# Modulation chunks summed in column quarters, four at a time, with the turn moved to the end of the projections

**Profile.** The page is one execution under the profiler, slowest core; times in us unless marked ns, Lnnn a source line. Parts: engine busy times, 40 slices in busy tenths (PEclk is TensorE's granted clock), DMA queues, the critical chain, the costliest instruction groups (busy, mean ns, idle before and its releaser), DMA issues. The chain is left out here.

```text
span 3737.8 us, 43468 instructions
## 1 busy us (share of the span) xinstructions
PE 3577.4 (96%) x17834; PEld 2954.4 (79%) x17834; DVE 1981.6 (53%) x3055; ACT 1222.0 (33%) x1918; POOL 149.4 (4%) x212
## 2 busy tenths in 40 slices
PE   6999999999999999999999998998999999989999
PEld 4888778678887888787678886887788878877887
DVE  5555566666456645566663356665322366553233
ACT  2222334532233222334532233634222354442222
POOL 1110100001000100100000001000000000000000
PEclk7999999999999999999999998999999999999999
DMA  7664321145443644321243432211333222113332
GB/s 241 223 202 131 82 88 46 51 147 186 141 141 106 221 158 136 96 68 46 59 130 116 130 113 52 69 35 51 90 90 124 96 58 68 35 51 102 90 107 79
DMA packets 438042, 397.75 MB, mean 106 GB/s; under 512 B 53779, under 2 KB 390275, under 8 KB 437844
## 3 DMA queue, kind: packets, MB, share of 16 engines
q1 hardware_dynamic: 413028, 310.53, 27.4%
q0 software_dynamic: 24816, 84.45, 6.6%
HBM read 390.14 MB, written 4.78 MB: 106 GB/s over the span
## 5 line engine op out<-in xcount | busy, mean ns | idle before, releaser
L163 PE MATMUL m_ps<-m_h_high,ffn_w_high 128*128 128x512 f32 x2100 | 823.1, 392 | 0.7 <-DVE ffn_w_low L170 0.7
L165 PE MATMUL m_ps<-m_h_high,ffn_w_low 128*128 128x512 f32 x2100 | 818.7, 390 | 0.0
L164 PE MATMUL m_ps<-m_h_low,ffn_w_high 128*128 128x512 f32 x2100 | 818.3, 390 | 0.0
L163 PEld LDWEIGHTS m_ps<-m_h_high,ffn_w_high 128*128 128x128 f32 x2100 | 395.8, 188 | 82.9 <-issue 0.9
L165 PEld LDWEIGHTS m_ps<-m_h_high,ffn_w_low 128*128 128x128 f32 x2100 | 394.9, 188 | 83.3
L164 PEld LDWEIGHTS m_ps<-m_h_low,ffn_w_high 128*128 128x128 f32 x2100 | 395.8, 188 | 81.4
L953 ACT ACTIVATE ffn_sil<-m_ps 128x512 f32<-128x512 f32 x132 | 79.1, 599 | 1136.6 <-PE m_ps L165 1136.6
L163 PE MATMUL m_ps<-ffn_w_high,ffn_hid_high 128*128 128x512 f32 x1056 | 412.3, 390 | 0.0
L165 PE MATMUL m_ps<-ffn_w_high,ffn_hid_low 128*128 128x512 f32 x1056 | 411.6, 390 | 0.0
L164 PE MATMUL m_ps<-ffn_w_low,ffn_hid_high 128*128 128x512 f32 x1056 | 411.4, 390 | 0.0
L993 DVE TENSOR_TENSOR ffn_hid<-ffn_sil,m_ps 128x512 f32<-128x512 f32 x110 | 75.6, 687 | 557.4 <-ACT ffn_sil L953 557.4
(11 more groups left out here) (478 smaller groups left out, 5555.2 us busy)
## 6 DMA issues: line engine op xcount, KB each, us to landing
m_raw<-in_ffn_w SPq DMA_DIRECT2D x176, 512.0 KB, 4.8
ffn_rows<-in_ada_w POOLq DMA_DIRECT2D x128, 512.0 KB, 5.0
ffn_rows<-in_ffn_w SPq DMA_DIRECT2D x88, 512.0 KB, 3.5
m_raw<-in_w_in SPq DMA_DIRECT2D x32, 1024.0 KB, 5.2
m_raw<-in_ffn_w_gate SPq DMA_DIRECT2D x44, 512.0 KB, 3.7
m_raw<-in_ffn_w_up SPq DMA_DIRECT2D x44, 512.0 KB, 4.8
ffn_rows<-in_ffn_w_down SPq DMA_DIRECT2D x44, 512.0 KB, 3.3
m_raw<-in_w_out SPq DMA_DIRECT2D x24, 512.0 KB, 4.8
```

The lines of the kernel that those rows point to most:

```text
L163: pe.matmul(out, sh, mh, start=first, stop=False, skip_group_check=True)
L164: pe.matmul(out, sh, ml, start=False, stop=False, skip_group_check=True)
L165: return pe.matmul(out, sl, mh, start=False, stop=last, skip_group_check=True)
```

**Old kernel.**

| what | value |
|---|---|
| time, median of 3 | 3750.51 us |
| profiled execution | 3739.64 us, span 3737.8 us |
| PE busy | 3577.4 us (96%) |
| DVE busy | 1981.6 us (53%) |
| ACT busy | 1222.0 us (33%) |
| PE granted clock, 60 to 80 us / 80 to 312 us | 0.86 / 1.00 |
| PE busy from 80 to 312 us (first FFN's projections) | 231.30 of 232.00 us |
| DVE idle before the weighted sums until `ada_w` pieces landed | 114.2 us, 37 times |
| 160 turns of 128x128 float32 (L2583) | 24.9 us busy |

**Reference program.**

```python
for l in range(DEPTH):                                   # DEPTH = 2
    mod = (silu(c) @ ada_w[l] + ada_b[l]).reshape(Bn, 3, 3, 1024)   # ada_w[l]: 1024 x 9216
    shift, scale, gate = mod[:, :, 0, None], mod[:, :, 1, None], mod[:, :, 2, None]
    h = x * (1 + scale[:, 0]) + shift[:, 0]
    y = (silu(h @ w1) * (h @ w3)) @ w2                   # 1024 -> 2816 -> 1024
    x = layer_norm(ALPHA * x + 0.5 * (1 + gate[:, 0]) * y, g, b)
    ...                                                  # mixer with [:, 1], second FFN with [:, 2]
```

**Patch.** Chunks are taken in groups of up to four. For a group TensorE does one product per chunk, with 32 columns of ones as the stationary operand and the part's 512 columns moving, each into its own 32 partitions of bank 7 (`sums_pe`). VectorE copies the bank to SBUF two steps later (`sums_dve`), TensorE turns the copy in four squares into bank 6 (`columns_pe`), and two steps later VectorE picks one column of each square per chunk (`columns_dve`). VectorE's copies stand in front of the weighted sums of their step. Six parts instead of three are kept, five of them in tiles of `hid` that are written later, for which the wait for the bias tape's store moves to f = 2. The sums are spread over 14 steps instead of 15, the finish moves from step 18 to 20, the turn into rows from behind projection 18 to behind projection 21, and the copy of the rows from step 20 to behind the loop.

```diff
--- before.py
+++ after.py
@@ -349,8 +349,8 @@
             low(DT - 1)
 
 
-ADA_SIGNALS = " ada0_landed ada1_landed ada_mac ada_partial ada_column mod_chain mod_ready mod_turned mod_copied mod_stored"
-ADA_K, ADA_PARTS = 2, 3
+ADA_SIGNALS = " ada0_landed ada1_landed ada_mac ada_column ada_copied ada_turned ada_placed mod_chain mod_ready mod_turned mod_copied mod_stored"
+ADA_K, ADA_PARTS, ADA_SIDE = 2, 6, 4
 
 
 class Ada:
@@ -369,10 +369,10 @@
     def sum(self, dve, S, n):
 
         chunk, k = n // (DT // ADA_K), ADA_K * (n % (DT // ADA_K))
-        part = self.part[:, chunk % ADA_PARTS, :]
+        part = self.parts[chunk % ADA_PARTS]
         dve.wait_ge([S.ada0_landed, S.ada1_landed][n % 2], 16 * (n // 2 + 1))
         if k == 0 and chunk >= ADA_PARTS:
-            dve.wait_ge(S.ada_column, chunk - ADA_PARTS + 1)
+            dve.wait_ge(S.ada_column, (chunk - ADA_PARTS) // ADA_SIDE + 1)
         for j in range(ADA_K):
             if k + j == 0:
                 dve.tensor_scalar(part, self.slots[:, n % 2, j, :], self.M.ccol[:, 0:1], None, ALU.mult).then_inc(S.ada_mac, 1)
@@ -381,14 +381,43 @@
                 dve.scalar_tensor_tensor(out=part, in0=self.slots[:, n % 2, j, :], scalar=self.M.ccol[:, k + j:k + j + 1],
                                          in1=part, op0=ALU.mult, op1=ALU.add).then_inc(S.ada_mac, 1)
 
-    def columns_pe(self, pe, S, chunk):
-
-        l, c = self.columns[chunk]
-        pe.wait_ge(S.ada_mac, DT * (chunk + 1))
+    def group(self, g):
+        return range(ADA_SIDE * g, min(ADA_SIDE * (g + 1), len(self.columns)))
+
+    def sums_pe(self, pe, S, g):
+
+        pe.wait_ge(S.ada_mac, DT * (self.group(g)[-1] + 1))
+        if g:
+            pe.wait_ge(S.ada_copied, g)
+        for t, chunk in enumerate(self.group(g)):
+            mm = pe.matmul(self.M.ps[32 * t:32 * (t + 1), 7, :], self.M.ones[:, 0:32], self.parts[chunk % ADA_PARTS], start=True, stop=True)
+        mm.then_inc(S.ada_column, 1)
+
+    def sums_dve(self, dve, S, g):
+
+        n = 32 * len(self.group(g))
+        dve.wait_ge(S.ada_column, g + 1)
+        if g:
+            dve.wait_ge(S.ada_turned, g)
+        dve.tensor_copy(self.sums[0:n, :], self.M.ps[0:n, 7, :]).then_inc(S.ada_copied, 1)
+
+    def columns_pe(self, pe, S, g):
+
+        n = 32 * len(self.group(g))
+        pe.wait_ge(S.ada_copied, g + 1)
+        if g:
+            pe.wait_ge(S.ada_placed, self.group(g)[0])
         for q in range(T // P):
-            mm = pe.matmul(self.M.ps[:, 7, 4 * c + q:4 * c + q + 1], self.part[:, chunk % ADA_PARTS, q * P:(q + 1) * P],
-                           self.M.ones[:, 0:1], start=True, stop=True)
-        mm.then_inc(S.ada_column, 1)
+            mm = pe.transpose(self.M.ps[:, 6, q * P:q * P + n], self.sums[0:n, q * P:(q + 1) * P], self.M.ident[0:n, 0:n])
+        mm.then_inc(S.ada_turned, 1)
+
+    def columns_dve(self, dve, S, g):
+
+        dve.wait_ge(S.ada_turned, g + 1)
+        turned = self.M.ps[:, 6, :].rearrange("p (q n) -> p q n", n=P)
+        for t, chunk in enumerate(self.group(g)):
+            c = self.columns[chunk][1]
+            dve.tensor_copy(self.cols[:, 4 * c:4 * (c + 1)], turned[:, :, 32 * t]).then_inc(S.ada_placed, 1)
 
     def places(self):
 
@@ -402,9 +431,9 @@
 
         M = self.M
         link = chain(dve, S.mod_chain)
-        dve.wait_ge(S.ada_column, len(self.columns))
+        dve.wait_ge(S.ada_placed, len(self.columns))
         for part, l, s, at in self.places()[0]:
-            shift, scale, gate = (M.ps[:, 7, 24 * s + 8 * w:24 * s + 8 * (w + 1)] for w in range(3))
+            shift, scale, gate = (self.cols[:, 24 * s + 8 * w:24 * s + 8 * (w + 1)] for w in range(3))
             bias = [M.columns[:, l, 24 * s + 8 * w:24 * s + 8 * (w + 1)] for w in range(3)]
             first, second = M.mod[:, at:at + 8], M.mod[:, at + 8:at + 16]
             if part == "shift":
@@ -856,7 +885,8 @@
         done_first = 1 if carried else 0
         if ada:
             ada.slots = rows[:, 0:2].rearrange("p s (k n) -> p s k n", k=ADA_K)
-            ada.part = sb("ada_part", ADA_PARTS, T)
+            ada.parts = [hid[:, FT - 1 - n, :] for n in range(5)] + [sb("ada_part", T)[:]]
+            ada.sums, ada.cols = sb("ada_sums", T), sb("ada_cols", 72)
         landed = mine.landed
         view = lambda w, s: w[:, s].rearrange("p (w k n) -> p w k n", w=2, k=DT)
 
@@ -891,9 +921,10 @@
                         pool.wait_ge(S.ada_mac, ADA_K * (n - 1))
                     ada.load(pool, S, n)
 
-        ada_last = FT - 7
+        ada_last = FT - 8
         ada_at = [f * ada.pieces // ada_last for f in range(ada_last + 1)] if ada else None
-        ada_chunks = lambda f: [c for c in range(len(ada.columns)) if ada_at[f - 1] < 4 * (c + 1) <= ada_at[f]]
+        ada_groups = lambda f: [g for g in range(-(-len(ada.columns) // ADA_SIDE))
+                                if 1 <= f <= ada_last and ada_at[f - 1] < 4 * (ada.group(g)[-1] + 1) <= ada_at[f]] if ada else []
 
         @block.tensor
         def _(pe):
@@ -901,9 +932,10 @@
                 s = f % 2
                 high, low = view(w_high, s), view(w_low, s)
                 bank = lambda which: M.ps[:, 2 * s + which, :]
-                if ada and 1 <= f - 2 <= ada_last:
-                    for c in ada_chunks(f - 2):
-                        ada.columns_pe(pe, S, c)
+                for g in ada_groups(f - 2):
+                    ada.sums_pe(pe, S, g)
+                for g in ada_groups(f - 4):
+                    ada.columns_pe(pe, S, g)
                 if f >= 2:
                     pe.wait_ge(S.hidden_done, f - 1)
                 if f == 0:
@@ -922,7 +954,7 @@
                             mm = product(pe, bank(which), (high[:, which, k], low[:, which, k]),
                                          (M.h_high[:, k, :], M.h_low[:, k, :]), k == 0, k == DT - 1)
                 mm.then_inc(S.projected, 1)
-                if ada and f == ada_last + 3:
+                if ada and f == ada_last + 7:
                     ada.turn_pe(pe, S)
 
             pe.wait_ge(S.rows_split, 1)
@@ -987,8 +1019,6 @@
                 low_part(dve, w_low[:, f % 2], M.raw[:, f % 2], w_high[:, f % 2]).then_inc(S.wide_split, 1)
 
             def hidden(f):
-                if kept and f == KEPT:
-                    dve.wait_ge(M.tape_stored, 16)
                 dve.wait_ge(S.silu_done, f + 1)
                 dve.tensor_tensor(hid[:, f, :], sil[:, f % 2, :], M.ps[:, 2 * (f % 2) + 1, :], ALU.mult).then_inc(S.hidden_done, 1)
 
@@ -1017,13 +1047,19 @@
             for f in range(2, FT):
                 hidden(f - 2)
                 split(f)
+                if kept and f == 2:
+                    dve.wait_ge(M.tape_stored, 16)
+                for g in ada_groups(f - 4):
+                    ada.sums_dve(dve, S, g)
+                for g in ada_groups(f - 6):
+                    ada.columns_dve(dve, S, g)
                 ada_pieces(f - 1)
                 if res and 2 <= f < 2 + TT:
                     res.tile_dve(dve, S, f - 2)
-                if ada and f == ada_last + 3:
+                if ada and f == ada_last + 6:
                     ada.finish_dve(dve, S)
-                if ada and f == ada_last + 5:
-                    ada.copy_dve(dve, S)
+            if ada:
+                ada.copy_dve(dve, S)
             down.scale_dve(dve, S, 0)
             hidden(FT - 2)
             down.scale_dve(dve, S, 1)
```

**Estimate beforehand.** TensorE was taken to bound the four FFN stages with modulation, so only its own time and new waits count. Sum: 3750.5 - 13 (saving) + 68 (late turn) + 8 (14 steps) + about 2 (clock) = 3816 us, range 3796 to 3838.

**Effect.** Change in run time: +2.1%.

The changed kernel takes 3826.38 us (median of 4, 3824.29 to 3830.58) against 3746.59 us for the kernel before: 1.0211 times as long, 95% interval 1.0195 to 1.0228, or 79.8 us more. The profiled span grew from 3737.8 to 3822.5 us, by 84.7 us; the profiled execution of before, 3739.64 us, lies 7 us under its median.

The account below looks back on a forecast made before the run.

Parts of the forecast that it names:

- The main cause: the turn behind the last projection: Between last projection and first down product, four FFNs: TensorE stands for turn, copy, loads, scaling, splitting; 17 us each, 68 us.
- the last hidden tile: Before the first down product: TensorE waits about 0.9 us more per stage, counted within the 17 us.
- The saving by summing in quarters: Modulation sums in the projections: 32 chunks at 0.9 us (29 us) become nine groups, about 16 us; saves some 13 us.
- The 14 steps: Weighted sums get 14 steps instead of 15: by estimate 8 us more, in the first stage.
- The clock behind the gaps: TensorE behind its gaps: a lower clock adds about 2 us.
- The way in which the time would have ended on the other side: Gate and rows there before TensorE asks: only the saving left, 3738 us; chance of faster 0.03.

**Why the prediction was right.**

**The main cause: the turn behind the last projection.** The forecast was that turn, copy, store, loads, scaling and splitting would leave their cover under the projections and stand on TensorE's path four times, 17 us each, 68 us. In the changed kernel TensorE waits four times between the last projection and the first down product, 15.5 to 17.3 us, 64.7 us in all, and behind each wait 12 to 14 products run at half clock. With the turn alone moved two projections back the changed kernel took 3752.07 us instead of 3826.38 us; with the late turn alone the kernel before took 3825.28 us instead of 3746.32 us. Nothing was made slower in itself: from the copy of the rows to the first scaling were 11 us before and after, in the first FFN. What counted was that gate and first `w_down` rows are loaded only behind the store of the modulation, so that a transpose of 0.27 us decides when a chain of some 16 us may begin. The forecast added 0.9 us a stage for the last hidden tile; no such wait came, since the products at half clock covered it, and that is most of the 3 us between 68 and 64.7.

**The saving by summing in quarters** was put at 13 us: nine groups at about 1.8 us for 32 chunks at 0.9 us. The size per group was right, 1.7 us in the FFN with 8 chunks, where 4.4 us were saved in fact. But it was taken as won in all four FFNs. In the one with 12 chunks TensorE waited 13.0 to 17.9 us beyond its products and the new sums (three executions), more than all its sums had cost before (12.4 us). The weighted sums end there at about the same time in every kernel, so their pace, set by the landing of the `ada_w` pieces, probably sets the end; no run shows it alone.

**The 14 steps** were put at 8 us, in the first FFN alone. That was too small: alone in the kernel before they cost 15 us (3761.74 us), 7.2 us in the first FFN's projections and 4.1 us in those of the FFN with 10 chunks, which the forecast had left out. Saving and steps together were to give 5 us; in the profile after the projections are 7.4 us longer. By the medians, too, the change with the turn moved two projections back, which leaves the new sums and the 14 steps, costs 5.8 us (3752.07 against 3746.32 us). The new sums do save: that kernel is 9.7 us under the kernel before with 14 steps (3761.74 us). The steps take more than that away.

**The clock behind the gaps** was put at 2 us, with no row for it. The trace shows about 11.5 us of it, 2.9 us a stage, products that start every 0.43 us instead of every 0.23 us. When TensorE was kept busy in the gap with 64 products that serve nothing, the products behind it ran at 0.23 us in three of the four stages, and the kernel took 3822.97 us instead of 3826.38 us. The net worth is smaller than the 11.5 us, since the products at full clock then wait for the last hidden tile.

**The way in which the time would have ended on the other side**, rows and gate there before TensorE asks, would have given 3738 us. It would have needed more than the `w_down` loads ahead of the store in SyncE's order, which the change left as it was: in the first FFN the gate, which is read back behind the store, lands some 6.5 us after the copy, and the scaling starts 10.9 us after it, when the first row is there. With the row there early, the gate alone would still have held the scaling; no run tried it.

The forecast of 3816 us fell 10 us short of the median; as growth, 65 us were forecast and 79.8 us measured. The main term was right for its reason, and the larger errors in the smaller ones point the same way, so that no luck brought the sum near. By the profiled executions, whose difference of 84.7 us is itself 5 us above that of the medians, the wait was 3 us too large, and the clock (by 9.5 us) and the steps with the lost saving (by 12.4 us) too small.

**What to carry to other kernels.**

When an instruction moves later, follow what stands behind its result in every queue, not only what reads it: here the loads of the next stage stood behind the store in SyncE's program order, the gate, in three of the four stages, because it is part of what was stored, the `w_down` rows, which need nothing of the modulation but a slot, by their place alone. Before counting a saving on the bounding engine, look in each stage for a second pace close behind it, here the landing of pieces through two slots; there the saving can turn into a wait, and a deadline one step earlier can cost most of a step (7.2 us of 10.9 us here). The gaps of 16 us on TensorE cost more than their length, as products behind them ran at half clock, but that stretch hid another wait, so of its 11.5 us only 3.4 us came back.

**What the runs showed of the hardware.**

Four float32 products with 32 stationary columns each, into four quarters of one bank's partitions, ran side by side almost fully: eight passes held the next product up by 1.11 us, where a pass over the whole array takes 0.54 us of busy time. The clock fell after a short wait: in the run that kept TensorE busy in the gaps a rest of 3.8 us stayed in the last of them, and the granted clock was still 1.00 over that rest and 0.57 from 2246 to 2250 us, where the products start every 0.43 us from the sixth on. Behind the rests of 1.1 and 2.2 us in the other three gaps they kept to 0.23 us.
